# Wide first loads, folded squares, and three pieces of work given to GpSimd in a hybrid attention block

**Profiler page.** One profiled execution on the slowest core, in us unless ns is written; L12 is line 12 of the kernel. 1 busy time (PEld: TensorE's weight loads), 2 busy tenths in 40 slices (PEclk: granted clock), 3 DMA queues, 4 the chain that ended last, 5 costly groups with the idle time before them and its releaser, 6 DMA issues.

```text
span 402.4 us, 6775 instructions; the slowest of 8 cores (395.3 to 402.4 us)
## 1 busy us (share of the span) xinstructions
PE 384.0 (95%) x2755; PEld 361.9 (90%) x2755; DVE 252.7 (63%) x358; ACT 209.0 (52%) x357; POOL 25.1 (6%) x37
## 2 busy tenths in 40 slices
PE   7789999999999999999899999999999999999990
PEld 5789999999999999999899998899889988999880
DVE  2582586587877865699875674376644774366534
ACT  4475472377666644444555584365444653456421
POOL 0022000000100000356000000000000000000000
PEclk9696898999999999999999999999999999999997
DMA  7899254435344354535673667644854567445303
GB/s 177 257 303 290 80 151 139 157 114 182 124 158 156 113 167 150 201 108 165 205 254 114 203 180 250 197 143 173 248 193 136 182 206 237 162 158 183 131 0 104
DMA packets 20078, 68.95 MB, mean 171 GB/s; under 512 B 2320, under 2 KB 3088, under 8 KB 20048
## 3 DMA queue, kind: packets, MB, share of 16 engines
q1 hardware_dynamic: 19728, 67.84, 52.0%
q0 software_dynamic: 320, 0.69, 0.6%
HBM read 66.78 MB, written 1.05 MB: 169 GB/s over the span
## 4 chain that ended last, share of the span: by engine, by line
issue 53%; PE 35%; DMA 4%; DVE 4%; POOL 2%; ACT 1%; SPq 0%; POOLq 0%; DVEq 0%
PE PS L241 9%; PE PS L242 8%; PE PS L243 8%; DMA RAW<-weights 3%; PE PS L293 3%; DMA XC<-xT 1%; PE PS L281 1%; PE PS L275 1%; PE PS L277 1%; PE PS L276 1%; POOL z_raw L1183 1%; DVE z_raw L1061 1%; POOL z_raw L1181 1%; DVE M_lo L1067 1%; DVE W_lo L784 1%
## 5 line engine op out<-in xcount | busy, mean ns | idle before, releaser
L784 DVE TENSOR_TENSOR W_lo<-RAW,W_hi 128x1024 fp32r<-128x1024 f32 (+1 forms) x120 | 149.1, 1245 | 42.1 <-ACT W_hi L550 38.9
L550 ACT ACTIVATE W_hi<-RAW 128x1024 fp32r<-128x1024 f32 (+1 forms) x120 | 125.8, 1049 | 90.0 <-PE PS L531 42.9
L241 PE MATMUL PS<-H_hi,W_hi 128*128 128x256 f32 (+1 forms) x504 | 145.8, 289 | 1.6 <-DVE W_lo L784 1.6
L242 PE MATMUL PS<-H_lo,W_hi 128*128 128x256 f32 (+1 forms) x504 | 144.0, 286 | 0.0
L243 PE MATMUL PS<-H_hi,W_lo 128*128 128x256 f32 (+1 forms) x504 | 144.0, 286 | 0.0
L241 PEld LDWEIGHTS PS<-H_hi,W_hi 128*128 128x128 f32 x504 | 97.7, 194 | 4.7 <-issue 4.1
L242 PEld LDWEIGHTS PS<-H_lo,W_hi 128*128 128x128 f32 x504 | 97.7, 194 | 0.1
L243 PEld LDWEIGHTS PS<-H_hi,W_lo 128*128 128x128 f32 x504 | 97.7, 194 | 0.0
L1096 DVE TENSOR_TENSOR q_raw<-q_raw 128x256 f32<-128x256 f32 x32 | 13.6, 425 | 35.9 <-ACT q_raw L751 35.9
L751 ACT ACTIVATE q_raw<-PS 128x256 f32<-128x256 f32 x32 | 12.3, 384 | 35.9 <-PE PS L243 35.6
L529 PE MATMUL PS<-W_hi,M_hi 128*128 128x512 f32 x64 | 25.0, 390 | 0.0
(11 more groups left out here) (170 smaller groups left out, 548.4 us busy)
## 6 DMA issues: line engine op xcount, KB each, us to landing
RAW<-weights SPq DMA_DIRECT2D x117, 512.0 KB, 3.9
RAW<-first SPq DMA_DIRECT2D x3, 384.0 KB, 9.1
mem_x<-memT SPq DMA_DIRECT2D x2, 512.0 KB, 7.5
yT<-G SPq DMA_DIRECT2D x4, 256.0 KB, 3.0
XC<-xT SPq DMA_DIRECT2D x3, 320.0 KB, 8.3
C<-small SPq DMA_DIRECT2D x1, 640.0 KB, 7.5
q_rot<-q_raw POOLq DMA_DIRECT2D x4, 128.0 KB, 6.5
mem_x<-gfin SPq DMA_DIRECT2D x1, 512.0 KB, 5.3
```

Of the source, the lines that this page charges most:

```text
L241: pe.matmul(out, wh, hi, start=start, stop=False, skip_group_check=shared)
L242: pe.matmul(out, wh, lo, start=False, stop=False, skip_group_check=shared)
L550: act.activation(W_hi[s % W_SLOTS][:, 0:n], RAW[s % RAW_SLOTS][:, 0:n], ACT.Copy).then_inc(sig["w_hi"], 1)
L784: dve.tensor_tensor(W_lo[s % W_SLOTS][:, 0:n], RAW[s % RAW_SLOTS][:, 0:n], f32(W_hi[s % W_SLOTS][:, 0:n]), ALU.subtract).then_inc(sig["w_l ...
```

**Starting point.**

- time, median of 3 runs: 404.21 us (403.49 to 405.56)
- the profiled execution: 404.35 us, span of its slowest core 402.4 us
- busy in that span: TensorE 384.0 us, VectorE 252.7, ScalarE 209.0, GpSimd 25.1
- TensorE from 22 to 27 us: 3.40 us of 5.00 busy
- mean of a `by_token` matmul (L277): 284 ns in the z strips, 330 ns in the memory strips

**Computes.**

```python
h = rms_norm(x, attn_norm_g)
q_a, k_a, v_a, z_b, q_m = jnp.split(h @ w_in, IN_SPLITS, axis=-1)
q_a, k_a = rope(q_a, positions), rope(k_a, positions)      # cos, sin of position * frequency
o_a = swa_sink_attention(q_a, k_a, v_a, swa_sinks)         # 8 heads, window of 128, chunks of 64
o_b = spatial_gating(gelu(z_b), ...)                       # mixes blocks of 128 positions
o_m = memory_cross_attention(q_m, *split(rms_norm(mem, mem_norm_g) @ w_mem_kv))   # 4 heads, 256 keys
gates = sigmoid(h @ w_gate + b_gate)
x = x + (gates_0 * (o_a @ wb_a) + gates_1 * (o_b @ wb_b) + gates_2 * (o_m @ wb_m)) @ w_out
x = x + square(relu(rms_norm(x, ffn_norm_g) @ w_ff1)) @ w_ff2
return rms_norm(x, final_norm_g)
```

**Change tried.**

- x and the first weights come in four transfers, one for each pair of feature blocks (the pair's x beside its weights), instead of nine; strip 5 is requested ahead of the small constants.
- ScalarE squares a whole pair in one instruction; VectorE folds the eight blocks of squares into one by three additions, for x and for mem; `token_stat` has then one product for each group of positions instead of eight.
- The rotary angles are computed by GpSimd in 12 steps instead of VectorE in 8.
- The division of the attention's weights by their sum is done by GpSimd, four instructions for each of the six tiles, instead of one on VectorE.
- One product of constants (`keep_warm`) runs in front of each later pair of blocks, and six instead of five at the start.
- The attention stands two gate strips later; the queries' rotation moves from the z and memory-query strips to the first two gate slots; ScalarE evicts the memory queries, unscaled, and the scale goes into the exponent.

```diff
+PAIR = 2 * TH + 2 * TOGETHER * P
+ATTEND = 2
...
+WARM = 6
 LO_AHEAD = W_SLOTS - 1
...
-            load_x(0)
-            load_first(0)
-            for j in range(1, FIRST):
-                load_x(j + 1)
-                load_first(j)
+            for j in range(FIRST):
+                part = slice(GAINS + j * PAIR if j else 0, GAINS + (j + 1) * PAIR)
+                sp.dma_start(XW[:, part], xw[:, part]).then_inc(first_loaded[j], 16)
+            load(4)
             sp.dma_start(POS[:], pos[0:1, :].partition_broadcast(P).squeeze(1)).then_inc(pos_loaded, 16)
-            load(4)
+            load(5)
             sp.dma_start(C[:, 0:C_BS - GAINS], small[:, 0:C_BS - GAINS]).then_inc(small_loaded, 16)
-            for s in range(5, 8):
+            for s in range(6, 8):
                 load(s)
...
-            def token_stat(src, pitch, out, starts, name):
+            def token_stat(src, out, starts, name):
 
                 for j, t in enumerate(starts):
-                    for k in range(KC):
-                        last = pe.matmul(out[:, j:j + 1], src[:, k * pitch + t:k * pitch + t + P], ones[:, 0:1],
-                                         start=k == 0, stop=k == KC - 1)
+                    last = pe.matmul(out[:, j:j + 1], src[:, t:t + P], ones[:, 0:1], start=True, stop=True)
                 last.then_inc(name, 1)
 
             H, O, M = (H_hi, H_lo), (O_hi, O_lo), (M_hi, M_lo)
+            def keep_warm(n):
+                for _ in range(n):
+                    pe.matmul(bank(7, T), warm[:, 0:P], warm, start=True, stop=True)
+
             def first_strips():
 
                 for k in range(KC):
                     j = k // 2
+                    if j and k % 2 == 0:
+                        keep_warm(1)
                     if j == 0:
                         pe.wait_ge(sig["half_lo"], k + 1)
...
-            pe.wait_ge(sig["x_squared"], KC)
-            token_stat(x_sq, TH, bank(5), WINDOWS, sig["x_stat"])
+            pe.wait_ge(sig["x_sum"], 3)
+            token_stat(x_sq, bank(5), WINDOWS, sig["x_stat"])
...
             for g in range(GATES):
                 for n in range(NCH):
-                    if g == 3 * n + 3:
+                    if g == 3 * n + 3 + ATTEND:
                         swa_turn(n)
-                    if g == 3 * n + 5:
+                    if g == 3 * n + 5 + ATTEND:
                         swa_pv(n)
                 for n in range(NCH):
-                    if g == 3 * n:
+                    if g == 3 * n + ATTEND:
                         swa_scores(n)
...
-            def x_square(k):
-                t = slice(k * TH, (k + 1) * TH)
-                act.activation(x_sq[:, t], X[:, t], ACT.Square).then_inc(sig["x_squared"], 1)
-
-            def mem_square(k):
-                t = slice(k * MEM, (k + 1) * MEM)
+                dst = q_raw[:, i - 1, :] if i else k_raw[:]
...
+            def evict_qm(j):
+
+                act.wait_ge(sig["strip_done"], QM_S + j + 1)
+                act.activation(qm[:, j * T:(j + 1) * T], bank((QM_S + j) % 2, T), ACT.Copy).then_inc(sig["act_evicted"], 1)
...
+            def mem_squares(j):
+                t = slice(2 * j * MEM, 2 * (j + 1) * MEM)
                 act.activation(mem_sq[:, t], mem_x[:, t], ACT.Square).then_inc(sig["mem_squared"], 1)
...
             split_hi(4)
-            for k in range(3):
-                x_square(k)
+            split_hi(5)
+            for j in range(FIRST):
+                x_squares(j)
             for i in range(TOGETHER):
                 evict(i)
-            split_hi(5)
-            for k in range(3, KC):
-                x_square(k)
             split_hi(6)
             evict(3)
             split_hi(7)
...
             split_lo(4)
+            split_lo(5)
+
+            def fold(tile, width, steps, squared, name):
+
+                dve.wait_ge(squared, 4)
+                for i in range(steps):
+                    n = width >> (i + 1)
+                    if i:
+                        dve.wait_ge(name, i)
+                    dve.tensor_tensor(tile[:, 0:n], tile[:, 0:n], tile[:, n:2 * n], ALU.add).then_inc(name, 1)
+
+            fold(x_sq, KC * TH, 3, sig["x_squared"], sig["x_sum"])
+            dve.wait_ge(small_loaded, 16)
             dve.tensor_scalar(neg_sink[:], col(C_SINK, 4), -1.0, None, ALU.mult).then_inc(sig["setup"], 1)
-            dve.wait_ge(pos_loaded, 16)
-            dve.tensor_scalar(ang[:], POS[:], col(C_INVF), None, ALU.mult).then_inc(sig["angle_step"], 1)
-            dve.wait_ge(sig["angle_step"], 1)
-            dve.tensor_scalar(turns[:], ang[:], 1.0 / 6.283185307179586, ROUND, ALU.mult, ALU.add)\
-               .then_inc(sig["angle_step"], 1)
-            dve.wait_ge(sig["angle_step"], 2)
-            dve.tensor_scalar(turns[:], turns[:], -ROUND, None, ALU.add).then_inc(sig["angle_step"], 1)
-            dve.wait_ge(sig["angle_step"], 3)
-            for j, part in enumerate(TWO_PI_PARTS):
-                dve.scalar_tensor_tensor(ang[:], turns[:], -part, ang[:], ALU.mult, ALU.add).then_inc(sig["angle_step"], 1)
-                dve.wait_ge(sig["angle_step"], 4 + j)
-            dve.tensor_scalar(ang[:], ang[:], 3.1415925, -3.1415925, ALU.min, ALU.max).then_inc(sig["angle"], 1)
-
...
+                elif s == QM_S:
+                    dve.tensor_scalar(st[:, ST_QSCALE:ST_QSCALE + NT], st[:, ST_RSTD + 1:ST_RSTD + 1 + NT], SCALE, None,
+                                      ALU.mult).then_inc(sig["q_scaled"], 1)
...
-                if s in (Z_S, QM_S, QM_S + 1):
-                    turn_queries((Z_S, QM_S, QM_S + 1).index(s))
+                if s == QM_S:
+                    fold(mem_sq, KC * MEM, 3, sig["mem_squared"], sig["mem_sum"])
...
+            def normalise(i):
                 dve.reciprocal(st[:, ST_RDEN:ST_RDEN + 4], st[:, ST_SUM:ST_SUM + 4]).then_inc(sig["rden_done"], 1)
-                dve.wait_ge(sig["rden_done"], i + 1)
-                dve.tensor_tensor(p3, p3, st[:, ST_RDEN:ST_RDEN + 4].unsqueeze(2).to_broadcast([P, 4, width]), ALU.mult)\
-                    .then_inc(sig["p_ready"], 1)
 
...
-            swa_head(0)
             for g in range(GATES):
+                if g == ATTEND:
+                    swa_head(0)
                 gate_slot(g)
+                if g == 0:
+                    turn_queries(0)
+                    turn_queries(1)
+                if g == 1:
+                    turn_queries(2)
                 for n in range(NCH):
-                    if g == 3 * n + 1 and n == 0:
+                    if g == 3 * n + 1 + ATTEND and n == 0:
...
+
+            pool.wait_ge(first_loaded[0], 16)
+            pool.wait_ge(pos_loaded, 16)
+            pool.tensor_scalar(ang[:], POS[:], col(C_INVF), None, ALU.mult).then_inc(sig["angle_step"], 1)
+            pool.wait_ge(sig["angle_step"], 1)
+            pool.tensor_scalar(turns[:], ang[:], 1.0 / 6.283185307179586, ROUND, ALU.mult, ALU.add)\
+                .then_inc(sig["angle_step"], 1)
+            pool.wait_ge(sig["angle_step"], 2)
+            pool.tensor_scalar(turns[:], turns[:], -ROUND, None, ALU.add).then_inc(sig["angle_step"], 1)
+            pool.wait_ge(sig["angle_step"], 3)
+            for j, part in enumerate(TWO_PI_PARTS):
+                pool.tensor_scalar(COS[:], turns[:], -part, None, ALU.mult).then_inc(sig["angle_step"], 1)
+                pool.wait_ge(sig["angle_step"], 4 + 2 * j)
+                pool.tensor_tensor(ang[:], ang[:], COS[:], ALU.add).then_inc(sig["angle_step"], 1)
+                pool.wait_ge(sig["angle_step"], 5 + 2 * j)
+            pool.tensor_scalar(ang[:], ang[:], 3.1415925, -3.1415925, ALU.min, ALU.max).then_inc(sig["angle"], 1)
 
             pool.wait_ge(sig["act_evicted"], 1)
             swap_halves(k_rot, k_raw, sig["k_swapped"])
...
+            def normalise(i, width):
+                pool.wait_ge(sig["rden_done"], i + 1)
+                for c in range(4):
+                    p = probs[i % 2][:, c * width:(c + 1) * width]
+                    pool.tensor_scalar(p, p, st[:, ST_RDEN + c:ST_RDEN + c + 1], None, ALU.mult).then_inc(sig["p_ready"], 1)
+
+            for n in range(3):
+                normalise(n, P)
...
                 power(st[:, c:c + 1], st[:, c:c + 1], 1, sig["ln_rstd"])
+            normalise(3, P)
+            for t in range(NT):
+                normalise(NCH + t, MEM)
```

More of the change, by code:

```diff
@@ L55 @@
 RAW_SLOTS, W_SLOTS = 4, 4
-WARM = 5
+WARM = 6
 LO_AHEAD = W_SLOTS - 1
@@ L77, with build @@
 ST_X1_SUM, ST_R2, ST_Y_SUM = 56, 58, 60
+ST_QSCALE = 48 + 16
 TWO_PI_PARTS = (6.28125, 0.00193023681640625, 5.062669515609741e-06, 7.6936233e-09)
 ROUND = 12582912.0
-def build(nc, xT, memT, pos, first, weights, small, gfin, yT):
+def build(nc, xw, memT, pos, weights, small, gfin, yT):
     ctx = ExitStack()
@@ L116, in build @@
         gate_in = [sb(f"gate_in{j}", [P, T]) for j in range(2)]
-        st = sb("st", [P, 64])
+        st = sb("st", [P, 66])
         neg_sink = sb("neg_sink", [P, 4])
@@ L123, in bank @@
```

(152 more changed lines are left out.)

80 lines of the change are left out of this document (40 added, 40 removed).

**Forecast.** The prediction took TensorE to bound the kernel, busy in nearly the whole span. About 15 us of savings less 5 to 6 us of new waits on GpSimd gave about 10 us net: 393.5 us, range 387 to 399.5 us.

**Effect.** Run time went up by 4.1%.

The changed kernel took 420.2 us (median of 4 runs, 419.97 to 423.39) against 404.0 us for the kernel before: a ratio of 1.0412, with an interval of 1.0355 to 1.047. It is 16 us slower.

What follows compares the result with a forecast made beforehand.

Steps and rivals of the forecast that it cites:

- the gains, put at 15 us: Savings on TensorE: 9.9 us from sums of squares, 4 us from half-speed steps, 1.6 us from idle time before a split.
- each division becomes four operations: Attention's six divisions on GpSimd: about 3 us each, covered by a 3.1 us gate strip; perhaps 0.5 us stall each, 3 us.
- The angles on GpSimd: Twelve steps of 11 to 16 us, ending near 31 us; rows of 1/rms come 2 to 3 us after the value strip.
- the sums of squares: Single-column products for x (7.84 us) and mem (3.47 us) fall to about 1.0 and 0.4 us: 9.9 us saved.
- the wide first transfers: At the start, the first block starts later and the last one earlier: about nothing in sum.
- the angles leaving VectorE: Ahead of the split ending at 26.8 us, TensorE's 1.6 us of idle time goes.
- the 4 us of half-speed steps: Slowed steps in the value strip (2.2 us) and memory strips (another 2 us) should mostly go: 4 us.
- The forecast's own counter-case: Slow GpSimd, 5.6 us divisions, ScalarE held up, lower clock: 16 us saved, over 20 lost, 409 us; slower had chance 0.05.

**Why the prediction was wrong.**

The forecast was 393.5 us, 10 us faster; the time was 420.2, 16 us slower. Two costs were sized far too small, one was not seen, and of the gains, put at 15 us, about half came.

**The main cause is the division on GpSimd.** With it alone put back on VectorE the changed kernel took 408.1 us instead of 420.2 (13.5 us less by the ratios to the kernel before), and the kernel before with that part alone took 420.3 us instead of 405.0. The trace of every core has TensorE idle for 9.9 us in front of four of the six transposes of the divided weights. From the first memory transposes to the last gate strip the kernel took 107.8 us with the division on GpSimd and 93.8 with it on VectorE (median of the eight cores): 14.0 us, the 9.9 of waits and some 4 at the lower clock behind them. In the 5 us after one such wait the granted clock was 0.66, part of them at 1.2 GHz instead of 2.4, and the matmuls stepped at 0.21 us instead of 0.12. TensorE of the changed kernel by window (us, length, busy and matmuls, granted clock, DMA share, GB/s):

```profile
92.00:97.00 5.00, 2.62 (x23) 1.00 0.47 158
97.00:102.00 5.00, 5.00 (x32) 0.66 0.08 27
```

It is busy for 2.62 of 5 us while GpSimd divides, and the granted clock is lower in the 5 us behind that.

The step of the forecast that failed was: each division becomes four operations, about 3 us, and one gate strip of 3.1 us covers it, leaving some 0.5 us each, 3 us in all. Both halves were wrong.

- The room is less than a strip. For the first tile the reciprocal, which gives GpSimd the factor, ends at 92.36 us, and the covering strip's last matmul starts at 94.14 and ends 0.28 later: about 2 us, as VectorE first evicts the strip before.
- The four operations took 2.3 to 5.8 us. The trace of the changed kernel, GpSimd's single instructions and those of VectorE and TensorE beside them (start, us):

```profile
92.18 0.18 DVE L959 RECIPROCAL st<-st 128x4 f32<-128x4 f32 x1
94.14 0.28 PE L230 MATMUL PS<-H_hi,W_lo 128*128 128x256 f32 x1
...
92.47 2.53 POOL L1198 TENSOR_SCALAR mem_x<-mem_x,st 128x128 f32<-128x128 f32 x1 [28.11 <-DVE st L959]
94.99 0.60 POOL L1198 TENSOR_SCALAR mem_x<-mem_x,st 128x128 f32<-128x128 f32 x1
...
92.28 1.20 DVE L871 SCALAR_TENSOR_TENSOR z_y<-z_raw 128x1024 f32<-128x1024 f32 x1
93.39 1.22 DVE L788 TENSOR_TENSOR W_lo<-RAW,W_hi 128x1024 fp32r<-128x1024 f32 x1
...
143.03 0.92 POOL L1198 TENSOR_SCALAR mem_x<-mem_x,st 128x256 f32<-128x256 f32 x1
143.47 0.42 DVE L839 TENSOR_TENSOR gate_in<-PS,x_rstd_bc 128x256 f32<-128x256 f32 x1 [1.21 <-PE PS L230]
...
163.34 0.92 POOL L1198 TENSOR_SCALAR mem_x<-mem_x,st 128x256 f32<-128x256 f32 x1
```

Undisturbed, 128 columns take GpSimd 0.60 us and 256 take 0.92, so four operations are 2.4 us for an attention tile, under the forecast 3, and 3.7 for a memory tile, which no strip covers. Of the 23.7 us that the 24 operations took, 6.7 were delay: the instruction that came 0.2 us behind a VectorE operation took 2.53 us: it ended only after that operation and the next one were done, at 94.6. VectorE's split of a strip, 1.2 us, stands in every gate slot; six of the 24 operations were lengthened in this way, to between 1.3 and 2.5 us. The Trainium skill's page "SBUF — State Buffer", section "Who interferes with whom", says that a VectorE instruction with two inputs in SBUF and a GpSimd instruction that reads SBUF exclude one another, the later one blocked until the first is done. This trace agrees, with 2.53 beside 0.60 us, but here the blocked instruction waited for two VectorE operations and not for one. An eviction that reads one of its inputs from PSUM (143.47 us) left GpSimd's 0.92 us as it was; no run varied the inputs on purpose.

The obvious rival was that GpSimd's work slows VectorE or TensorE's strips as such. It falls: with the division on VectorE and GpSimd multiplying a tile that nobody reads, 30.2 us of work, the kernel took 407.0 us, and the stage from the first memory transposes to the last gate strip was as long as without that work (93.8 us both, median of the cores). What costs is that TensorE waits for the product. Whether GpSimd could divide in time with two strips to cover it was not run.

**The angles on GpSimd cost about 9 us, where 2 to 3 were forecast.** Putting them back on VectorE as well took the time from 408.1 to 399.4 us. The forecast had GpSimd end them near 31 us; they ended at 33.9. It had seen that ScalarE waits for the angles before it scales the sums (at 34.8 us). The step that failed is what comes after: the swap of keys and queries, 4.4 us of issuing transfers, stands behind the angles in GpSimd's queue and ahead of the power for 1/rms, which so starts at 38.3. The rows of 1/rms reached TensorE at 39.9 us instead of 33.8, and the strips behind that wait started at half speed (granted clock 0.67 from 40.0 to 48.8 us): 11 to 23 steps at 0.21 us instead of 0.12 on every core, and none on seven of the eight with the angles on VectorE. What the swap costs alone was not run. GpSimd also slowed VectorE here: the three additions of the fold took 4.05 us beside the angles and 2.88 without them; the value strip behind them ran at a clock of 0.56 on the slowest core, but it still ended ahead of the rows.

**A wait that the forecast didn't price:** the queries' rotation in the first two gate slots. Its last step follows the eviction of the second gate strip, and TensorE waits 2.6 us for it. With division, angles and rotation all back on VectorE where they were, the kernel took 396.4 us, the stage from the first memory transposes on shrank by these 2.6 us (93.8 to 91.2, median of the cores), and what stands ahead of it grew by 1.3, where TensorE waits longer for the fold of mem's squares on three of the eight cores (3.8 to 4.8 us, against 1.9). How much of it a better place would give stays open.

**What was right** is the largest gain, the sums of squares: 9.9 us were forecast, and the single-column products of x fell from 7.84 to 0.83 us, those of mem from 3.47 to 0.76. That the wide first transfers would be about nothing in sum held too: the strip behind the first ones starts at 20.7 us before and at 20.0 after (medians of the cores). But of the forecast 15 us (1.6 of which hang on the angles leaving VectorE) only about 8 are there with division, angles and rotation back where they were (396.4 us). Two terms fell short. The folding brought a wait of its own, 1.9 us of TensorE for mem's squares on every core. And the 4 us of half-speed steps went only in part: with division and angles on VectorE the value strip runs at full speed, as forecast, but behind that new wait the memory strips have 12 to 26 such steps on seven of eight cores, about as many as before (15 to 18 on every core).

**The forecast's own counter-case was nearer to it:** GpSimd at the slow end of its rows beside a busy VectorE, 5.6 us for a division, TensorE waiting, the angles holding up ScalarE, the clock falling, and 409 us. In kind that is what happened, and its loss of over 20 us was near the measured 25 (13.5 for the division, 9 for the angles, 2.6 for the rotation); its 16 us of gains were about twice what came. Being slower had a chance of 0.05, though the rows it rested on, 0.74 to 1.39 us for an operation, made four of them 3 to 5.6 us; the forecast's sum took the low end.

**What to carry to other kernels.**

Before work is moved to GpSimd, measure the room between the instruction that frees it and the one that needs it, and size the work by the slow end of GpSimd's rows, since VectorE's large operations hold it up (0.60 us became 2.53). Look at what already stands in GpSimd's queue behind the new work: here a tiny power of three columns, which the whole front waited for. And a wait of 2 to 4 us on TensorE can cost more than itself, as the next steps may run at the lower clock: four waits of 9.9 us in sum cost 14.0.

**What the runs showed of the hardware that was not expected.**

The same wait of 2.56 us on TensorE, in front of the first scores, was followed by 15 or 16 steps at half speed on three cores of the changed kernel with the division on VectorE, and by none on the other five.

On GpSimd an instruction with one operation was slower than one with two: on 320 columns the addition of a constant took 1.02 us, and the clamp of the angles, two operations with constants, 0.45. The multiplication by a value per partition, one operation, took 0.60 us for 128 columns and 0.92 for 256. The chain's multiplications of 320 columns by one constant took 1.13 to 2.13 us with VectorE busy beside them. Why one operation takes longer than two is not shown.
